# Four places for projected values, one for convolution matrices, exact bf16 pieces for 28 norms, and four banks for the first output projection, in an eight-core Trainium2 kernel

**Profiler page.** The page is one execution under the profiler, slowest core; times in us unless marked ns, Lnnn a source line. Parts: engine busy times, 40 slices in busy tenths (PEclk is TensorE's granted clock), DMA queues, the critical chain, the costliest instruction groups (busy, mean ns, idle before and its releaser), DMA issues.

```text
span 2412.7 us, 31189 instructions; the slowest of 8 cores (2394.5 to 2412.7 us)
## 1 busy us (share of the span) xinstructions
PE 2317.9 (96%) x12178; PEld 1076.0 (45%) x12412; DVE 1538.6 (64%) x2431; ACT 1146.6 (48%) x1792; POOL 218.4 (9%) x412
## 2 busy tenths in 40 slices
PE   5968999999999999999999999999999999999997
PEld 2433444444444444444444444444444444444444
DVE  4455758679837982746667735866993599355255
ACT  4556536445434553365354654644544264424034
POOL 1000110000100010000101000000000001010110
PEclk9988999999999999999999999999999999999998
DMA  9996876544545454567754476654444445466564
GB/s 214 206 189 121 167 139 137 99 83 71 84 70 83 71 83 70 83 122 162 133 109 83 81 169 127 139 107 78 69 80 71 77 69 92 69 107 141 92 97 111
DMA packets 112738, 262.60 MB, mean 109 GB/s; under 512 B 12112, under 2 KB 47184, under 8 KB 112592
## 3 DMA queue, kind: packets, MB, share of 16 engines
q0 software_dynamic: 58752, 192.18, 47.9%
q1 hardware_dynamic: 53840, 68.42, 10.1%
HBM read 422.29 MB, written 17.83 MB: 182 GB/s over the span
## 4 chain that ended last, share of the span: by engine, by line
PE 92%; DMA 2%; ACT 2%; DVE 2%; issue 1%; SPq 0%; POOL 0%; DVEq 0%; ACTq 0%
PE ps L970 92%; DMA sb_R<-x 1%; DMA ud<-sb_ust 1%; ACT sb_Y L756 1%; ACT sb_hT L756 0%; DVE sb_R L506 0%; ACT sb_xT L873 0%; DVE sb_R L518 0%; DVE sb_R L516 0%; ACT sb_xT L532 0%; ACT sb_sgF L616 0%; DVE sb_lnQ L434 0%; DVE sb_lnS L432 0%; DVE sb_hT L618 0%; ACT sb_vbt L681 0%
## 5 line engine op out<-in xcount | busy, mean ns | idle before, releaser
L970 PE MATMUL ps<-sb_xT,sb_wF 128*128 128x512 bf16 x5508 | 1229.5, 380 | 18.4 <-ACT sb_xT L532 10.7
L970 PEld LDWEIGHTS ps<-sb_xT,sb_wF 128*128 128x128 bf16 x5632 | 549.0, 98 | 682.9 <-issue 18.9
L970 PE MATMUL ps<-sb_hT,sb_wF 128*128 128x512 bf16 x2581 | 575.4, 379 | 3.6 <-issue 0.5
L618 DVE TENSOR_TENSOR sb_hT<-ps,sb_sgF 128x512 bf16<-128x512 f32 x352 | 242.6, 689 | 411.8 <-PE ps L970 390.7
L616 ACT ACTIVATE sb_sgF<-ps 128x512 f32<-128x512 f32 x352 | 209.7, 596 | 504.8 <-PE ps L970 502.1
L970 PEld LDWEIGHTS ps<-sb_hT,sb_wF 128*128 128x128 bf16 x2640 | 257.5, 98 | 314.1 <-issue 4.8
L425 ACT ACTIVATE sb_lnX<-sb_R 128x512 f32<-128x512 f32 (+1 forms) x231 | 140.6, 614 | 356.0 <-DVE sb_R L597 202.1
L597 DVE TENSOR_TENSOR sb_R<-sb_R,ps 128x512 f32<-128x512 f32 (+1 forms) x264 | 176.6, 669 | 182.6 <-PE ps L970 178.0
L970 PE MATMUL ps<-sb_xT,sb_wM 128*128 128x512 bf16 x992 | 232.2, 389 | 40.7 <-ACT sb_xT L873 24.2
L543 ACT ACTIVATE sb_R<-sb_R,sb_cst 128x512 f32<-128x512 f32 (+1 forms) x262 | 199.4, 793 | 10.1 <-DVE sb_R L518 5.5
L354 POOL DMA_DIRECT2D sb_wF<-wgu x198 | 104.7, 529 | 1080.7 <-PE ps L970 1080.7
(11 more groups left out here) (104 smaller groups left out, 1326.9 us busy)
## 6 DMA issues: line engine op xcount, KB each, us to landing
sb_wF<-wgu POOLq DMA_DIRECT2D x198, 512.0 KB, 5.5
sb_wF<-wd POOLq DMA_DIRECT2D x120, 352.0 KB, 4.5
sb_x<-ud SPq DMA_DIRECT2D x128, 287.5 KB, 6.7
sb_wM<-win POOLq DMA_DIRECT2D x32, 512.0 KB, 7.6
sb_wM<-wout POOLq DMA_DIRECT2D x32, 512.0 KB, 6.5
ud<-sb_ust SPq DMA_DIRECT2D x64, 144.0 KB, 6.5
sb_Y<-sb_Y SPq DMA_DIRECT2D x112, 64.0 KB, 3.6
y<-sb_R SPq DMA_DIRECT2D x12, 512.0 KB, 6.5
```

Of the source, the lines that this page charges most:

```text
L618: S.op("dve", lambda e: e.tensor_tensor(out=hT[:, jj, h * NT:(h + 1) * NT], in0=ps[:, bu, :], in1=sgF[:, i, :], op=ALU.mult), reads=[("PS" ...
L970: r = self.e.matmul(*a, **k)
```

**Starting point.**

| what | value |
|---|---|
| runs | 2418.18, 2414.70, 2412.09 us; median 2414.7 |
| profiled execution | 2414.25 us; span 2412.7 on the slowest core (core 7), 2394.5 on the fastest (core 5) |
| busy on core 7 | TensorE 2317.9, VectorE 1538.6, ScalarE 1146.6, POOL 218.4 us |
| chain that ended last | TensorE 92% of the span, DMA 2%, ScalarE 2%, VectorE 2% |

**Reference program.**

```python
def layer_norm(x, g, b):
    mu = jnp.mean(x, -1, keepdims=True); xc = x - mu
    return xc * lax.rsqrt(jnp.mean(xc * xc, -1, keepdims=True) + LN_EPS) * g + b
def conformer_conv(x, ...):                        # D = 1024
    val, gate = jnp.split(x @ w_in + b_in, 2, axis=-1)
    h = val * jax.nn.sigmoid(gate)
    h = causal_depthwise_conv(h, w_dw) + b_dw      # 31 taps, one filter per channel
    return jax.nn.silu(layer_norm(h, ln_g, ln_b)) @ w_out + b_out
def multiscale_pool(x, ...):                       # trailing means over 2, 4, 8, 16 tokens, by channel group
    return ((mean - x) @ w_grp + b_grp) * scale
def swiglu(x, ...):                                # width 2816
    return (jax.nn.silu(x @ w_gate) * (x @ w_up)) @ w_down
for i in range(4):                                 # alpha = 8 ** 0.25
    mix = conformer_conv(x) if i % 2 == 0 else multiscale_pool(x)
    x = layer_norm(alpha * x + mix, ln1_g[i], ln1_b[i])
    x = layer_norm(alpha * x + swiglu(x), ln2_g[i], ln2_b[i])
```

**Patch.** There are four edits. (1) `w4` has one place instead of two. (2) `ust` has four places instead of three, so the place indices turn modulo 4. (3) The first output projection (`FREE`) turns through banks 0 to 3 instead of 2 and 3. (4) 28 of the norms take a new path, `split`: the convolution layers' first norms except those of the first two quarters of layer 0, the pooling layers' first norms, and the second norms except those of the last two quarters of layer 3. On it each fp32 sum is taken apart into three bf16 numbers: ScalarE casts the sum to bf16 (the high piece), VectorE subtracts it, ScalarE casts what is left (the middle piece), VectorE subtracts again and what is left is read as the low piece. Three bf16 matmuls with a bf16 matrix `onesb` of 1/1024 add up in one bank. 1/1024 is exact in bf16, and so are the three pieces. The high and middle piece lie in the two halves of a place of `lnX`, the low one in the sum's own memory.

```diff
-        w4 = sb("w4", [128, 2, 32, 32], BF16)
-        ust = sb("ust", [128, 3, 2, XW], BF16)
+        w4 = sb("w4", [128, 1, 32, 32], BF16)
+        ust = sb("ust", [128, 4, 2, XW], BF16)
...
+        onesb = sb("onesb", [128, 128], BF16)
...
+            S.op("dve", lambda e: e.memset(onesb[:], 1.0 / D), writes=[("OB",)], dur=0.2, boost=BOOST)
...
+        def pieces(t, tk):
+
+            i = flip("lnX")
+            p = lnX[:, i, :].bitcast(BF16)
+            hi, mid, lo = p[:, 0:NT], p[:, NT:NP], t.bitcast(BF16)[:, 0:NT]
+            S.op("act", lambda e: e.activation(out=hi, in_=t, func=AF.Copy), reads=tk, writes=[("LX", i)], dur=0.65)
+            S.op("dve", lambda e: e.tensor_tensor(out=t, in0=t, in1=hi, op=ALU.subtract),
+                 reads=tk + [("LX", i)], writes=tk, dur=DV)
+            S.op("act", lambda e: e.activation(out=mid, in_=t, func=AF.Copy), reads=tk, writes=[("LX", i)], dur=0.65)
+            S.op("dve", lambda e: e.tensor_tensor(out=lo, in0=t, in1=mid, op=ALU.subtract),
+                 reads=tk + [("LX", i)], writes=tk, dur=DV)
+            return (hi, mid, lo), ("LX", i)
+
-        def ln_finish(st, tiles, banks, out):
+        def ln_finish(st, tiles, banks, out, split=False):
...
+            if split:
+                for t, tk, bk in ((s_, sk, bm), (q_, qk, bq)):
+                    three, pk = pieces(t, tk)
+
+                    def mm(e, three=three, bk=bk):
+                        ins = None
+                        for j in range(3):
+                            ins = e.matmul(ps[:, bk, :], onesb[:], three[j], start=(j == 0), stop=(j == 2))
+                        return ins
+                    S.op("pe", mm, reads=tk + [pk, ("OB",)], writes=[("PS", bk)], dur=3 * PE_MM)
+            else:
...
-            ln_finish(st, tiles, banks, ln2_out(q, L, part))
+            ln_finish(st, tiles, banks, ln2_out(q, L, part), L < DEPTH - 1 or q < 2)
...
-        FREE = {"in": (0, 1), "cv": 2, "o": (2, 3), "ln": (2, 3), "st": 2, "st1": 2}
+        FREE = {"in": (0, 1), "cv": 2, "o": (0, 1, 2, 3), "ln": (2, 3), "st": 2, "st1": 2}
...
-            i = flip("ust", 3)
+            i = flip("ust", 4)
...
-                j = (i + 2) % 3
+                j = (i + 3) % 4
...
-                iw = flip("w4")
+                iw = flip("w4", 1)
...
-                b = bk["o"][c % 2]
+                b = bk["o"][c % len(bk["o"])]
...
-            ln_finish(bk["st1"], tiles, bk["ln"], ln1_out(q, L))
+            ln_finish(bk["st1"], tiles, bk["ln"], ln1_out(q, L), L > 0 or q > 1)
...
-            ln_finish(st, tiles, banks, ln1_out(q, L))
+            ln_finish(st, tiles, banks, ln1_out(q, L), True)
```

More of the change, by code:

```diff
@@ L481, in ln_finish, with mm @@
             n = width(st)
-            def mm(e):
-                e.matmul(ps[:, bm, 0:n], onesm, s_, start=True, stop=True)
-                return e.matmul(ps[:, bq, 0:n], onesm, q_, start=True, stop=True)
-            S.op("pe", mm, reads=sk + qk + [("C0",)], writes=[("PS", bm), ("PS", bq)], dur=1.75 * n / NT)
+            if split:
[8 more added lines that the diff above has]
+            else:
+                def mm(e):
+                    e.matmul(ps[:, bm, 0:n], onesm, s_, start=True, stop=True)
+                    return e.matmul(ps[:, bq, 0:n], onesm, q_, start=True, stop=True)
+                S.op("pe", mm, reads=sk + qk + [("C0",)], writes=[("PS", bm), ("PS", bq)], dur=1.75 * n / NT)
             i = flip("lnX")
@@ L937, in build @@
         consts()
-        S.op("dve", lambda e: e.memset(ust[:, :, :, 15 + NH:XW], 0.0), writes=[("UX", i) for i in range(3)], dur=0.1,
+        S.op("dve", lambda e: e.memset(ust[:, :, :, 15 + NH:XW], 0.0), writes=[("UX", i) for i in range(4)], dur=0.1,
              boost=9 * BOOST)
```

**Estimate beforehand.** TensorE, busy 96% of the span and full from 350 to 2300 us, was taken as the bound. Norms, fill, early copies and matrix place summed as 2414.25 - 11.6 - 3.7 - 3.0 + 1.4 = 2397 us, range 2386 to 2408.

**After the run.** The kernel now needs 0.92% less time.

The changed kernel takes 2393.1 us, the kernel before 2416.0 (medians of 20 runs each). In some executions cores of one half of the chip show a lower granted clock and take longer: where that made more than about 1% they are left out of every ratio, and of the profiles of `w1only` and `ust3_b`, which show it on cores 4 to 7 and on cores 4 and 5, only cores 0 to 3 are used. The ratio is 0.9908, 95% interval 0.9898 to 0.9918: by it **22.2 us less**, 19.8 to 24.6. Forecast were 2397 us and 17 us less.

What follows compares the result with a forecast made beforehand.

Steps and rivals of the forecast that it cites:

- The 28 norms: In TensorE's full stretch, six bf16 matmuls replace two fp32 sums, saving 0.415 us per norm, 11.6 us in all.
- small waits eat the saving: Rival: 0.4 us of waiting at each norm where VectorE is dense, giving 2408 us; chance 0.07.
- the pieces come too late: Rival: half the 2.6 us chain of casts and subtractions is bare at each norm, giving 2433 us; chance 0.06.
- The fill of the head: Near 300 us, before layer 2's pooled start: a fourth place removes the fill's store wait, gaining TensorE 3.7 us (0 to 3.7).
- One matrix place: At the convolution tap groups: builds wait for the single place, costing 1.4 us in eight short gaps (0 to 7).
- The early copies: First output projection: four places leave one head copy waiting for an older store; 3 us gained, between -8.45 and +3.2.
- if the head is reached as long after the store as now: First output projection: the remaining copy comes 7.2 us after its store, so waits 11.6 us against 8.45, losing 3.2.
- The rule on completions: Stores to DRAM: completion marks land after all earlier writes of that DMA engine, so a further place hastens none; 3.2 us worse.
- the store waits only move: Rival: store waits before layer 2 and the output projection persist, so places give nothing; 2404.1 or 2407.3 us; chance 0.20.

Runs made afterwards that it cites:

- w1only: The kernel before with one place for the convolution matrices instead of two; ratio 1.0013 (0.9984 to 1.0041).
- ust3_b: The changed kernel with three places for projected values instead of four, repeated on another chip beside the changed kernel; ratio to the kernel before 0.9974.
- places_banks: The changed kernel with fp32 sums back in all norms, its four places, one matrix place and four banks kept; ratio to the kernel before 0.9955.
- two: The changed kernel with two bf16 pieces per sum instead of three, the low piece left out; ratio to the kernel before 0.9854.
- late: The changed kernel with the planner reckoning the pieces' casts and subtractions at 0.01 us each, their work unchanged; ratio to the kernel before 0.9997.
- ust3: The changed kernel with three places for projected values instead of four; ratio to the kernel before 0.9953.
- order3: The changed kernel with four places in memory and in the waits, but a planner that reckons with three; ratio to the kernel before 0.9931.
- order3_b: The changed kernel planned with three places but holding and waiting with four, repeated on another chip; ratio to the kernel before 0.9922.
- norms_only: The kernel before with only the 28 norms in pieces; two matrix places, three places for projected values and two banks stay; ratio 0.9965.
- o2: The changed kernel with two banks instead of four for the first output projection; ratio to the kernel before 0.9919.
- after_b: The changed kernel unaltered, measured again on another chip; ratio to the kernel before 0.9918 (0.9903 to 0.9932).

**Why the prediction was right, and where its sizes were off.**

**The 28 norms: right.** 11.6 us were worked out; the changed kernel's rest is 12.1 us shorter than that of `places_banks`, and taking a third of the matmuls away (`two`) brought 12.0 for 12.1. Six matmuls take 1.29 us (predicted 1.295). I took the chain to be covered, because the rows had moved; `late` showed that this is the reason: with the rows where they had been, 21.6 us are lost, which is more than the saving. The rivals "small waits eat the saving" and "the pieces come too late" are therefore real mechanisms, at 0.77 us per norm, but of another order than this kernel's. The chain is longer than I reckoned (4 to 5 us, not 2.6); the 33 rows, 7.1 us, cover that too.

**The fill of the head: right.** Its 5.45 us of waiting and TensorE's 3.7 us are gone; on no core of the changed kernel does TensorE wait there for the sums, where three of the eight did before (3.8, 2.1 and 3.7 us). The place does it, not the order: in the order planned with three places the fill waits for a store on four of the eight cores of `ust3`, up to 6.39 us, and on none of `order3` and `order3_b`. What I left out is the clock: behind this wait it fell to 0.50 on the same three cores.

**One matrix place: 1.4 us forecast, 0.2 of idle time measured**, one wait in the place of another, and 1.7 us of clock on three cores. The mechanism was not the one that I had summed: in the eight short gaps between tap groups no group waits for its build.

**The early copies: the mis-sized term.** I took 3 us, between 3.2 lost and 8.45 gained, because the copy that remained would wait for a store issued at 147.81 or thereabouts. On core 7 it does not wait at all:

```profile
161.89 0.69 DVE L812 TENSOR_TENSOR sb_R<-sb_R,ps 128x512 f32<-128x512 f32 x1 [8.88 <-PE ps L996]
162.49 0.17 DVE L718 COPY sb_ust<-sb_uh 128x30 bf16<-128x30 bf16 x1
163.73 0.69 DVE L812 TENSOR_TENSOR sb_R<-sb_R,ps 128x512 f32<-128x512 f32 x1 [1.07 <-PE ps L996]
```

The projection starts at 158.25 (before: 152.41), since TensorE now waits 7.5 us for the transposes; by then the older store has landed. The step that failed is "if the head is reached as long after the store as now". The store that this copy has to wait for was issued at 148.92 (forecast: 147.81), but it took 11.1 us, not 18.8, and the copy is reached 13.6 us after it, not 7.2. On cores 1 and 3 the copy waits 3.1 and 2.0 us, on the other six not at all. What the term came to is read best from the core with the latest first feed-forward: 200.9, 203.6, 205.5 and 203.5 us in the profiled executions with three places (before, `norms_only`, `ust3`, `ust3_b`), 203.4 in the mean, and 190.2 to 197.6, in the mean 195.0, in the nine with four. That is 8.4 us, or 7.9 with the 200.9 of `w1only`'s cores 0 to 3; on the one chip of the last three runs it is 203.5 against 196.2 and 195.1. It lies at the upper bound that I had written beside the 3, and so close by luck, since the bound was the sum of two waits on one core. The profile of before (200.9) was the earliest of its kind and that of after (197.6) the latest of its kind, which fits the profiled pair's 18.3 us where the runs show 22.2. The banks, which I had counted toward this term, show no part in it (`o2`).

With these sizes the sum is 2414.25 - 11.6 - 3.7 - 8.4 + 0.2 = 2390.8, against 2393.1 measured. The fill does not delay every slow core, and the clock behind the matrix place's wait is not in the sum; either may be the difference.

**The rule on completions.** I weighed the Trainium skill's page DMA: Bandwidth & Descriptors, section Queues, rings and completion order, against my forecast: by it a further place cannot hasten a store. The runs agree with that much (27.1 and 26.6 us in the same order). They don't bear out what I drew from it, a loss of 3.2 us. The forecast and the rival "the store waits only move" both had the older store right, but took its flight and the time at which the copy is reached from the old order.

**What to carry to other kernels.**

When an engine is full, replace its work by work on engines that have slack, and give the scheduler the true length of the new chain: the same change with the chain left out of the plan gained nothing. One more buffer behind a slow store pays not by a quicker store but by waiting for an older one; so ask how old the store will be when the place is next written, in the new order. To tell what a buffer does from what it does to a planner's order, plan with the old number and wait with the new.

**What the runs showed that I had not expected.**

- Fixed waits of TensorE of 9.8 and 8.3 to 9.5 us, found on all cores, were shortened by the new order to 7.0 and 5.9 to 6.3, and it was worth nothing to the slowest core: with them back (`order3_b`) the first feed-forward began at 186.1 to 195.1 us, in the changed kernel's 180.6 to 196.2 (`after_b`). On the latest cores of the changed kernel (0, 5 and 7, in `after_b` 0 and 3) TensorE waits 7.3 to 9.4 us for the transposes, elsewhere 2.8 at most. Why there is open.
- The last store ahead of the first output projection took 16.5 to 30.9 us on the 36 cores of the profiles planned with three places (`before`, `ust3`, `ust3_b`, `order3`, `order3_b`), whether three or four were in memory; in the changed kernel's order it took 8.8 to 13.1 us on 14 of 16 cores, and 17.2 and 18.5 on the other two (both in `after_b`).
- A stop of TensorE costs more than the idle time that the profile prints beside a row: on core 1 of `late` 16.1 us were printed, 20.0 were lost from start to start, and the mean rest grew by 21.6. A wait of some microseconds can cost clock on top: it fell to 0.50 behind the wait of 2.68 us on three cores of the changed kernel and not on the other five, and behind that of 5.4 us on all eight of `o2`.
